# The last eight units of the modulation rows summed between the heads of the attention

**Trace summary.** How to read it: one execution, slowest core, us unless ns; L and a number is a source line. 1 busy time by engine, 2 the same in 40 slices (tenths; PEclk the granted TensorE clock), 3 DMA queues, 4 the chain that set the end, 5 groups by cost and what they waited for, 6 DMA issues and landing times.

```text
span 839.7 us, 8063 instructions; the slowest of 8 cores (827.1 to 839.7 us)
## 1 busy us (share of the span) xinstructions
PE 671.0 (80%) x2602; PEld 394.8 (47%) x2602; DVE 496.4 (59%) x1183; ACT 303.3 (36%) x683; POOL 170.6 (20%) x198
## 2 busy tenths in 40 slices
PE   3489999999997999899896893966748387477666
PEld 1487554444655999676595341322213133132222
DVE  0744657756688889442483956557484654834434
ACT  3523467648775733443213130312112031221111
POOL 2002001111101000000031352433415243253220
PEclk9599888889989999999987898898979878698899
DMA  7994945518321030603779899999999999999995
GB/s 238 337 280 161 292 156 153 199 63 288 101 63 26 11 105 1 225 2 110 241 237 354 262 332 340 342 344 327 333 346 336 331 338 343 341 335 343 329 337 180
DMA packets 51835, 199.00 MB, mean 237 GB/s; under 512 B 14609, under 2 KB 15377, under 8 KB 34129
## 3 DMA queue, kind: packets, MB, share of 16 engines
q0 software_dynamic: 23408, 151.27, 53.2%
q1 hardware_dynamic: 28386, 47.22, 17.8%
HBM read 197.39 MB, written 1.08 MB: 236 GB/s over the span
## 4 chain that ended last, share of the span: by engine, by line
PE 53%; DMA 26%; DVE 12%; ACT 4%; issue 3%; SPq 1%; POOL 0%; POOLq 0%; DVEq 0%; ACTq 0%
DMA arena<-uv_tab,idx 20%; PE pair L2138 18%; PE pair L1868 11%; PE pair L1821 4%; PE pair L558 3%; DMA arena<-uv_tab,half_idx 3%; DMA arena<-x 2%; PE pair L1678 2%; PE pair L1631 1%; PE pair L1596 1%; DVE arena L2007 1%; DVE m_ix L1920 1%; PE pair L767 1%; PE pair L1304 1%; PE pair L1349 1%
## 5 line engine op out<-in xcount | busy, mean ns | idle before, releaser
L1868 PE MATMUL pair<-arena,diag 128*128 128x512 f32 x512 | 261.9, 668 | 119.2 <-ACT diag L1901 117.6
L2007 DVE CUSTOM_DVE_ANT_0 arena<-arena 128x1024 f32<-128x1024 f32 x128 | 155.4, 1224 | 148.7 <-DMA arena<-uv_tab,idx 148.5
L1868 PEld LDWEIGHTS pair<-arena,diag 128*128 128x128 f32 x512 | 105.9, 214 | 275.4 <-ACT diag L1901 157.3
L1792 POOL DMA_INDIRECT arena<-uv_tab,idx x126 | 132.9, 1054 | 403.2 <-PE pair L1868 221.0
L2138 PE MATMUL pair<-arena 128*128 128x512 f32 (+1 forms) x368 | 157.0, 590 | 0.0
L1901 ACT ACTIVATE diag<-ident,act 128x128 f32<-128x128 f32 x128 | 45.8, 395 | 197.9 <-DVE act L1994 180.4
L2138 PEld LDWEIGHTS pair<-arena 128*128 128x128 f32 x368 | 70.2, 209 | 76.5 <-issue 76.5
L670 DVE SCALAR_TENSOR_TENSOR own_rows<-arena,c_sb,own_rows 128x512 f32<-128x512 f32 x64 | 48.1, 751 | 18.0 <-DMA arena<-w_rows 16.2
L1912 ACT ACTIVATE gel<-dots 128x2 f32<-128x2 f32 (+1 forms) x66 | 13.3, 202 | 100.1 <-DVE dots L2007 100.1
L686 POOL DMA_DIRECT2D arena<-w_rows x32 | 17.1, 534 | 115.9 <-DVE own_rows L670 115.9
L833 ACT ACTIVATE own_rows<-arena,cut 128x1024 f32<-128x1024 f32 x32 | 36.5, 1141 | 0.3
(11 more groups left out here) (310 smaller groups left out, 841.2 us busy)
## 6 DMA issues: line engine op xcount, KB each, us to landing
arena<-w_rows POOLq DMA_DIRECT2D x32, 512.0 KB, 5.4
arena<-w_in SPq DMA_DIRECT2D x6, 2048.0 KB, 16.7
arena<-w_mod SPq DMA_DIRECT2D x8, 1024.0 KB, 31.9
arena<-w_query SPq DMA_DIRECT2D x4, 2048.0 KB, 9.3
arena<-x SPq DMA_DIRECT2D x2, 2048.0 KB, 15.3
arena<-w_out SPq DMA_DIRECT2D x2, 2048.0 KB, 10.1
arena<-row_tab SPq DMA_DIRECT2D x2, 1024.0 KB, 8.8
arena<-row_tab SPq DMA_DIRECT2D x4, 512.0 KB, 4.2
```

Of the source, the lines that this page charges most:

```text
L1792: pool.indirect_dma_start(out=ring[j % RING], out_offset=None, in_=uv_tab[:, :], in_offset=row).then_inc(row_in[j % RING], 16)
L1868: ins = pe.matmul(bank(hf), diag[j % 4][:, :], uv[:, D + hf * HALF:D + (hf + 1) * HALF], start=(j == 0), stop=(j == NJ - 1))
L2007: dve.tensor_tensor_reduce(out=junk[j % 2], in0=uv[:, 0:D], in1=h2, scale=1.0, scalar=0.0, op0=ALU.mult, op1=ALU.add, accum_out=dots[:, j: ...
```

**Old kernel.**

| what | value |
|---|---|
| time, median of 3 runs | 837.57 us (837.36 to 885.72) |
| time of the profiled execution | 841.44 us |
| its span, slowest core | 839.7 us (cores 827.1 to 839.7) |
| granted TensorE clock by core | 0.881 to 0.908 |
| TensorE busy | 671.0 us (80%) |
| VectorE busy | 496.4 us (59%) |
| ScalarE busy | 303.3 us (36%) |
| GpSimd busy | 170.6 us (20%) |
| chain that ended last | TensorE 53%, DMA 26%, VectorE 12%, ScalarE 4% |
| VectorE sums of the units (64) | 48.1 us, idle before them 18.0 us |

**Task.**

```python
sh1, sc1, g1, sh2, sc2, g2 = jnp.split(jax.nn.silu(c) @ w_ada[l] + b_ada[l], 6, axis=-1)
h = modulate(rms(x), sh1, sc1).astype(x.dtype)
proj = h @ w_in[l]
ya = dsa_attention(...)          # 8 heads
yb = gated_deltanet(...)         # chunked recurrence, triangular inverses
mix = jnp.concatenate([ya, yb], axis=-1).astype(x.dtype) @ w_out[l]
x = x + (g1[:, None, :] * mix).astype(x.dtype)
h = modulate(rms(x), sh2, sc2).astype(x.dtype)
y = peer(h, w_query[l], sub_keys[l], u_tab[l], v_tab[l])
x = x + (g2[:, None, :] * y).astype(x.dtype)
```

**Modification.** The last 8 of the 32 units are summed in the attention, one behind the copy "t" of each head. Their weights go into three other slots, where decayed keys (`kdec`) and scaled values (`bv`) of the recurrence were; GpSimd waits for the last reads of those and issues the loads after its part of the recurrence. The other 24 units are spread anew over the convolutions, and what waited for all 32 units to reuse the first three slots waits for 24.

```diff
--- before.py
+++ after.py
@@ -57,6 +57,7 @@
 ROW_W = HALF
 ROW_K = KC // 4
 UNITS = 4 * (D // ROW_W) * (KC // ROW_K)
+UNITS_SOONER = 3 * UNITS // 4
 
 
 def weight_segments(w_mod, w_first, w_in, w_out, w_query):
@@ -211,6 +212,7 @@
         qse, o_sb = (r.take(HP) for _ in range(2))
         sqj, yb = invT[2], invT[3]
         assert r.at <= RW
+        late_slots = [Region(RH + (NT - 2) * HP + i * ROW_K * ROW_W).take(ROW_K, ROW_W) for i in range(3)]
         upper = Region(RW).take(NT, HP)
         r = Region(RT1)
         beta_rows = [r.take(2, HP)]
@@ -658,6 +660,9 @@
         def row_half(n):
             return rows[:, n // 2, (n % 2) * HALF:(n % 2 + 1) * HALF]
 
+        def row_slot(u):
+            return (row_slots if u < UNITS_SOONER else late_slots)[u % 3]
+
         def row_unit_dve(dve, step, u):
 
             r, block, x = u // 8, u // 4 % 2, u % 4
@@ -667,7 +672,7 @@
             dve.wait_ge(unit_in[u % 3], 16 * (u // 3 + 1))
             for i in range(ROW_K):
                 kc = ROW_K * x + i
-                ins = dve.scalar_tensor_tensor(out=acc, in0=row_slots[u % 3][:, i, :], scalar=c_sb[:, kc:kc + 1],
+                ins = dve.scalar_tensor_tensor(out=acc, in0=row_slot(u)[:, i, :], scalar=c_sb[:, kc:kc + 1],
                                                in1=acc, op0=ALU.mult, op1=ALU.add)
                 if i < ROW_K - 1:
                     step(ins)
@@ -675,15 +680,19 @@
                     ins.then_inc(row_sum, 1)
             dve.wait_ge(row_sum, u + 1)
 
-        def row_units_pool(pool):
-            for u in range(UNITS):
+        def row_units_pool(pool, u0, u1):
+            for u in range(u0, u1):
                 if u == UNITS // 4:
 
                     pool.wait_ge(proj_mm, KV0)
                     pool.memset(raw[:, :, 0:HIST], 0.0).then_inc(cleared, 1)
+                if u == UNITS_SOONER:
+
+                    pool.wait_ge(d_ds, OWN)
+                    pool.wait_ge(d_res, NT)
                 if u >= 3:
                     pool.wait_ge(row_sum, u - 2)
-                pool.dma_start(row_slots[u % 3], w_rows[u]).then_inc(unit_in[u % 3], 16)
+                pool.dma_start(row_slot(u), w_rows[u]).then_inc(unit_in[u % 3], 16)
 
         def row_bank(n):
             return (0, 1, 0, 1, 6, 7, 2, 3)[n]
@@ -1203,7 +1212,7 @@
         def low_pool(pool, step, k):
 
             if k == 0:
-                pool.wait_ge(row_sum, UNITS)
+                pool.wait_ge(row_sum, UNITS_SOONER)
             else:
                 pool.wait_ge(inv_out, 16)
             step(pool.memset(low_inv, 0.0))
@@ -1270,7 +1279,7 @@
         def low_in_sp(sp, k):
 
             if k == 0:
-                sp.wait_ge(row_sum, UNITS)
+                sp.wait_ge(row_sum, UNITS_SOONER)
             else:
                 sp.wait_ge(low_done, k)
             sp.wait_ge(low_moved, LOW_MOVED * k + LOW_OUT)
@@ -2054,7 +2063,7 @@
         PE_BEFORE[KV0 + 11] += [(pre_pe, c, "a") for c in range(3)]
 
         UNITS_SOON = 3
-        UNITS_AT = (9, 14, 19, 24, 28, 32)
+        UNITS_AT = (7, 11, 15, 18, 21, 24)
 
         @block.scalar
         def _(act):
@@ -2206,6 +2215,8 @@
                     rec(n, *piece)
                 elif kind != "rows":
                     attention_dve(dve, step, kind, n)
+                    if kind == "t":
+                        row_unit_dve(dve, step, UNITS_SOONER + n)
             residual_dve(dve, step)
             experts_dve(dve, step)
 
@@ -2302,8 +2313,9 @@
 
             pool.wait_ge(first_mm, 5)
             pool.memset(rows[:, :, :], 0.0).then_inc(cleared, 1)
-            row_units_pool(pool)
+            row_units_pool(pool, 0, UNITS_SOONER)
             delta_pool(pool, step)
+            row_units_pool(pool, UNITS_SOONER, UNITS)
             gather_pool(pool)
             finish_pool(pool, step)
```

**Effect.** Run time went up by 0.76%.

The changed kernel takes 844.94 us (median of 14 runs) against 838.06 us (median of 14): the ratio is 1.0076, with a 95% interval from 1.0055 to 1.0097. It is slower by about 6.4 us, past the end of the range that was given. Runs in which one die was at a lower clock are left out of every ratio and of the times of the last three experiments; on the chip of the first four experiments every run had such a die, so their times stand without a ratio.

The account below looks back on a forecast made before the run. It took a TensorE-bound stretch in front and a mostly TensorE attention chain as bounds: 0 in front, +1.3 to +3 us at head 2, +0.3 us later, 837.6 + 2.2 = 839.8 us, range 836.5 to 843.5 us.

Parts of the forecast that it names:

- the front gives nothing back in time: Front: 12.0 us of VectorE sums are taken out, and none of them was expected back on the clock.
- up to 3 us could be gained if the triangular inverses came forward: Front: an earlier VectorE might bring the triangular inverses forward, gaining up to 3 us.
- the sums nearly fit between the heads: Attention: a 1.50 us unit nearly fits VectorE's 1.41 us wait; about 0.1 us for each of three heads, 0.3 us.
- all eight loads might come late: Attention: slots free only one unit earlier, weights share engines; each head stalls 2 us more, 856 us; over-2%-slower chance 0.03.
- the first unit is late: Head 2: load there at 356.5 us, sums end at 358.0 us; the slip passes through the exponential to the end.
- The size of that slip: Head 2's score reduction: about 1.3 us late, perhaps 3 us when the query weights' load shares the DMA engines.

Follow-up runs that it names:

- the last three experiments: Changed kernel unedited, 847.41 us; kernel before plus three unsummed loads and a wait, 844.39 and 850.30 us; changed kernel, late units summed one head later, 840.3 us.
- the first four experiments: Changed kernel with: weights behind late loads, 844.21 us; late sums one head later, 843.12 us; late loads left out, 845.15 us; last eight units left out, 843.67 us.

**Why the prediction was wrong.**

The main cause: VectorE stands still behind the copy of head 0 until the first late unit has landed, 4.98 us on the slowest core, and the score reduction of head 2, which the chain runs through, stands behind that wait. With the same sums placed one head later, so that only this wait was gone, the kernel took 840.3 us where the changed kernel took 847.41 us and the kernel before 841.12 us, all on one chip. With the three loads and the wait put into the kernel before, and no sum moved, it took 844.39 and 850.30 us in two runs.

- That the front gives nothing back in time: nothing was lost there, but a small gain is likely. With the front of the change alone, and the last eight units left out, the kernel took 843.67 us against 844.46 us of the kernel before on the same chip, and the means, 843.3 and 845.1 us, are 1.8 us apart with a standard error of 0.7 us. With each late unit one head later the attention was 1.2 us longer than before (56.7 against 55.5 us), and yet the kernel took no longer. From 130 to 238 us TensorE was busy throughout, but for 0.04 us on one core, in the profiles of both kernels, so such a gain would have to come through its granted clock; no run here shows whether the change raises it.
- That up to 3 us could be gained if the triangular inverses came forward: they gave nothing. From the end of the projections to the scaling of the recurrence's output the cores took 95.6 us in the mean before and 95.5 us after.
- That the sums nearly fit between the heads, 0.3 us in all: the place was right, the size was too small. With the sums kept and their loads left out, against the kernel without these sums, the seven units behind head 2 cost 0.75 us, and the first one 0.71 us ahead of it. That all eight loads might come late, at 856 us, did not happen: in the profile after, only the first late unit of each core waited for its load (2.8 to 5.9 us).
- That the first unit is late, and that its slip goes through the exponential to the end: right as a mechanism. The chain after runs from the load through head 2's reduction, the exponential and the next copy to TensorE.
- The size of that slip is the step that failed. It was put at 1.3 us, perhaps 3 us, from a landing 5.4 us after the issue, which is the median of the 32 loads of the front. Measured: 9.33 us on the slowest core (7.2 to 10.3 us over the eight), issued 0.55 us behind the end of the residual, and a slip of 5.1 us in the mean of the eight cores (3.6 to 6.7 us), of which 0.7 us are the sums and 4.4 us the wait. SyncE issues 2 MB of query weights 2.1 us ahead of the three loads, released one step earlier in the recurrence, and the DMA engines were 0.99 busy from 345 to 355 us. With these weights held back until the three loads had landed, the first was there within 4.3 us on six cores, where VectorE did not wait for it, and 4.7 and 5.5 us after its issue on the other two. The prediction named this load and took 3 us at most for it. An estimate by bytes comes closer: 2048 KB and three times 512 KB are 3.67 million bytes, and at the 335 GB/s of that window they need 11.0 us. From the issue of the weights, at 342.82 us, that is 353.8 us, and the first unit was there at 354.3 us. Why it was there earlier on some cores is not shown. By the Trainium skill, "DMA: Bandwidth & Descriptors", section "Issuing engines are not separate DMA queues", transfers started by the sync engine and by GpSimd end up on the same DMA engines and interleave there; the trace agrees, as the weights' own time from issue to landing grew from 8.2 us on the slowest core before to 13.3 us.
- One term was missing, and so put at nothing: TensorE's clock. TensorE was idle for 6.36 us on the slowest core, and then eight transposes took 1.94 us instead of 1.04 us and sixteen products 2.87 us instead of 1.95 us, with a granted clock of 0.66 from 355 to 365 us against 1.00 around it. Of the 1.8 us that the attention lost behind head 2 in the mean, about 1.0 us is left for this beside the 0.75 us of sums; this is a remainder and was not measured by itself. With the wait alone put into the kernel before, and no sums, the part behind head 2 grew by 1.5 us. By the Trainium skill, "TensorE: Matmul & The Clock Gate", section "Part 1: The HAM clock gate (the "warmup" mystery)", the array's default state is the throttled one and activity releases it; the trace agrees, as the granted clock was back at 1.00 from 365 us, with TensorE busy again.

In sum the attention lost 0.7 + 4.4 + 0.75 + 1.0 = 6.9 us, and the kernel 6.4 us, 0.0076 of 838.06 us; the 0.5 us between them are not told apart from noise or a gain in front. The forecast of 839.8 us stood 2.2 us over the time before; its own terms make 1.6 to 3.3 us, the middle of which is 2.45 us.

**What to carry to other kernels.**

When work moves to a stage where its engine idles, look first at where its data must land. Here the slot came free at the edge of two stages, 2.1 us behind the issue of the next stage's weights; in such a place cost the first load by all the bytes in flight and not by a median landing. On an engine that runs in order, put the first use of such a load one step later; here this took back 7.1 us with the work unchanged. A wait that leaves TensorE idle can be charged twice, by its length and by a lower clock behind it. And look at what the move can win: the front that lost 12.0 us of VectorE's work was bound by TensorE, and even with the wait gone the kernel was not shown to be faster than before (ratio 0.9989, interval 0.9956 to 1.0023).

**What the runs showed of the hardware.**

- A gap of TensorE can cost more than itself, and not always. In the kernel before with only the wait added, gaps of 2.48 and 2.50 us on two cores cost nothing behind them (the rest of the attention took 52.8 us as before), gaps of 2.56 and 2.67 us on two others 1.5 and 1.7 us, and one of 5.55 us 2.9 us, its sixteen products taking 3.62 us instead of 1.95 us. The granted clock stayed at 1.00 behind the first two and fell behind the others. The loss did not grow steadily with the gap: 4.09 and 4.55 us cost 2.7 and 2.6 us behind them, and 6.24 us cost 1.9 us.
- The granted clock in the front differs by die from run to run: the end of the projections (marked by GpSimd's clearing behind them) lay between 239 and 259 us over the profiled cores of all kernels that these runs compare. For core 0 the windows from 130 to 160 us show TensorE busy throughout, at a granted clock of 0.85 in the kernel before and of 1.00 after (the columns are those of the windows above):

```profile
130.00:160.00 30.00, 30.00 (x82) 15.10 (x81) 22.90 (x30) 23.39 (x45) 4.77 (x9) 0.85 0.58 175
...
130.00:160.00 30.00, 30.00 (x89) 14.77 (x88) 20.13 (x26) 24.18 (x48) 4.24 (x9) 1.00 0.47 142
```

This spread is more than the whole effect under study, so marks inside the attention told more than spans.
